# Two adaptive-gain sums in PSUM columns of their own, and a SyncE wait a few lines later

## The edit

Of `hg`'s two blocks in a turn, the first (b=0) is summed into `pss[:, 3, 496:504]`, the second stays in 504:512. VectorE reads the second block of the turn before at p=14 of the next turn rather than at p=3, beside the first block, which it reads at p=14 as before; the same holds for `qa`'s last block, read in `hg`'s first turn. TensorE's waits on `ada_out` at p=4 and before the first block's sum ask for one block less. In SyncE's queue the wait for all earlier gate steps (for `hg`, those of `qa`, since the slots are shared) stands just before the job's first gate load and no longer at the start of the job's first turn; `hg`'s first gate load is issued at p=0, after the raw load of that position.

```diff
--- before.py
+++ after.py
@@ -539,6 +539,8 @@
             def load_gate(j, i, k):
 
                 s, b = k % j.ring, k // DT
+                if is_first(i) and j.a0 and k == 0:
+                    sp.wait_ge(gate_used, j.a0)
                 if k >= j.ring or not is_first(i):
                     sp.wait_ge(gate_used, j.a0 + i * len(j.ada) + k - j.ring + 1)
                 if not is_static(i):
@@ -547,8 +549,6 @@
                              ).then_inc(gate_in[s], 16)
 
             def job_turn(j, i, final):
-                if j.ada and is_first(i) and j.a0:
-                    sp.wait_ge(gate_used, j.a0)
                 if is_first(i) and j.name == "out":
                     sp.wait_ge(SH["lo"], HGH)
                 for p in range(j.n):
@@ -1149,10 +1149,10 @@
                     ins = nc.vector.scalar_tensor_tensor(acc[:, :], slots[s][:, :], ck, acc[:, :], ALU.mult, ALU.add)
                 ins.then_inc(gate_used, 1)
 
-            def gate_result(m):
+            def gate_result(m, b=0):
 
                 dve.wait_ge(ada_mm, m + 1)
-                nc.vector.tensor_tensor(mod[:, ds(m * 4 + 4 * ADA_FIRST, 4)], pss[:, 3, 504:512:2],
+                nc.vector.tensor_tensor(mod[:, ds(m * 4 + 4 * ADA_FIRST, 4)], pss[:, 3, 504 - 8 * b:512 - 8 * b:2],
                                         par[:, ds(m * 4 + 4 * ADA_FIRST + PAR["b_ada"][0], 4)], ALU.add).then_inc(ada_out, 1)
 
             def job(j, dest, after=None, side=None, peel=False):
@@ -1167,13 +1167,13 @@
                             hs = half_slot(j, p)
                             nc.vector.tensor_tensor(w_lo[:, hs, :, :], raw[:, slot_of(j, p), :, :],
                                                     w_hi[:, hs, :, :].bitcast(F32), ALU.subtract).then_inc(raw_used, 1)
-                        if j.ada and p == 3 and (j.name == "hg" or not is_first(i)):
+                        if j.ada and p == (14 if j.name == "hg" else 3) and (j.name == "hg" or not is_first(i)):
                             gate_result(j.m0 + j.blocks * i - 1)
                         if j.name in LATE and p == 3 and is_first(i):
                             gate_result(J[LATE[j.name]].m0 + J[LATE[j.name]].iters * J[LATE[j.name]].blocks - 1)
                         for b in range(j.blocks):
                             if sum_at(j, b) is not None and p == sum_at(j, b) + 1:
-                                gate_result(j.m0 + j.blocks * i + b)
+                                gate_result(j.m0 + j.blocks * i + b, j.name == "hg")
                         for k, a in enumerate(j.ada):
                             if a == p:
                                 gate_step(j, i, k)
@@ -1796,10 +1796,11 @@
             def mm(out_, l, r_, start=True, stop=True):
                 return nc.tensor.matmul(out_, l, r_, start=start, stop=stop)
 
-            def gate_sum(acc):
+            def gate_sum(acc, b=0):
 
                 for t in range(4):
-                    ins = mm(pss[:, 3, 504 + 2 * t:506 + 2 * t], acc[:, t * P:(t + 1) * P], ones[:, 0:2])
+                    o = 504 - 8 * b + 2 * t
+                    ins = mm(pss[:, 3, o:o + 2], acc[:, t * P:(t + 1) * P], ones[:, 0:2])
                 ins.then_inc(ada_mm, 1)
 
             def job(j, xs, ready=None, side=None, tile=lambda kk: kk):
@@ -1839,8 +1840,9 @@
 
                 def gate_block(j, i, b):
                     pe.wait_ge(gate_used, j.a0 + i * len(j.ada) + DT * (b + 1))
-                    pe.wait_ge(ada_out, j.m0 + j.blocks * i + b)
-                    gate_sum(GATES[j.name][0][i if j.name == "qa" else b])
+                    own = j.name == "hg" and b == 0
+                    pe.wait_ge(ada_out, j.m0 + j.blocks * i + b - own)
+                    gate_sum(GATES[j.name][0][i if j.name == "qa" else b], own)
                 turns(pe, j.iters, turn)
                 if j.name == "out":
                     gate_block(j, j.iters - 1, j.blocks - 1)
@@ -1971,7 +1973,7 @@
                         mm(pss[:, 1, :], C_("rope_swap"), proj[:, ds(2 * b, 2), :].rearrange("p a s -> p (a s)")
                            ).then_inc(S1["qswap"], 1)
                     if p == 4:
-                        pe.wait_ge(ada_out, 2 * b + J["hg"].m0)
+                        pe.wait_ge(ada_out, 2 * b + J["hg"].m0 - 1)
                         pe.wait_ge(S1["lo"], b + 1)
                         pe.wait_ge(S1["qr"], b + 1)
                         pe.wait_ge(S1["kv_now"], b + 1)
```

## What the kernel has to compute

```python
mod = (c @ w_ada[l] + b_ada[l])[:, None, :]
shift1, scale1, gate1, shift2, scale2, gate2 = jnp.split(mod, N_MOD, axis=-1)
h = rmsnorm(x, g_pre_mix[l]) * (1.0 + scale1) + shift1
proj = h @ w_in[l]
q_a, k_a, v_a, q_h, f_h, i_h, g_h, gate_a, gate_h = jnp.split(proj, splits, axis=-1)
...
y_a = sliding_window_attention(qa, ka, va, attn_sinks[l]) @ w_attn_proj[l]
...
x = x + gate1 * rmsnorm(y, g_post_mix[l])
h = rmsnorm(x, g_pre_ffn[l]) * (1.0 + scale2) + shift2
...
x = x + gate2 * rmsnorm(y, g_post_ffn[l])
```

## Baseline

| | before |
|---|---|
| median of 3 runs (lowest to highest) | 2724.86 us (2722.4 to 2725.21) |
| the profiled execution, its time | 2723.09 us |
| its span | 2721.2 us |
| PE busy | 2595.9 us (95%) |
| DVE busy | 1821.9 us (67%) |
| ACT busy | 1317.3 us (48%) |
| mean granted TensorE clock | 0.974 |

### One profiled run, no edit

How to read it: one execution, slowest core, us unless ns; L and a number is a source line. 1 busy time by engine, 2 the same in 40 slices (tenths; PEclk the granted TensorE clock), 3 DMA queues, 4 the chain that set the end, 5 groups by cost and what they waited for, 6 DMA issues and landing times.

```text
span 2721.2 us, 42007 instructions
## 1 busy us (share of the span) xinstructions
PE 2595.9 (95%) x15018; PEld 2251.5 (83%) x15018; DVE 1821.9 (67%) x2222; ACT 1317.3 (48%) x1701; POOL 31.0 (1%) x36
## 2 busy tenths in 40 slices
PE   5889989999997999999999989999999999999997
PEld 4778878888786888888888868888888888888886
DVE  6879997778767555677555555556567774477764
ACT  1435555566444444434444445545555554455542
POOL 0000000000000000000000000020000000000000
PEclk8689999999998999999999999999999999999999
DMA  9888984555584666698666554554555556555564
GB/s 372 315 282 294 305 289 131 164 154 157 181 280 126 188 186 187 221 305 271 186 186 188 182 155 148 171 164 145 162 178 185 185 185 201 186 170 185 188 202 135
DMA packets 491944, 550.70 MB, mean 202 GB/s; under 512 B 18776, under 2 KB 448864, under 8 KB 491840
## 3 DMA queue, kind: packets, MB, share of 16 engines
q1 hardware_dynamic: 489840, 542.10, 62.4%
q0 software_dynamic: 2000, 7.22, 0.9%
HBM read 547.14 MB, written 2.11 MB: 202 GB/s over the span
## 4 chain that ended last, share of the span: by engine, by line
PE 79%; DVE 9%; issue 5%; ACT 3%; DMA 2%; SPq 1%; DVEq 0%; ACTq 0%; POOL 0%
PE psg L1797 73%; PE pss L1797 5%; DVE w_lo L1168 2%; DVE gate_acc_mix L1149 2%; ACT w_hi L657 2%; DMA raw<-in_w_in 1%; DVE first_acc L1246 1%; SPq L521 1%; DMA stage<-in_w_ada 0%; DVE proj L1132 0%; DMA raw<-in_w_out 0%; DVE Pq L1376 0%; ACT X L738 0%; ACT sq L738 0%; PE pss L1985 0%
## 5 line engine op out<-in xcount | busy, mean ns | idle before, releaser
L1797 PE MATMUL psg<-X,w_hi 128*128 128x512 f32 x4512 | 1607.8, 402 | 27.9 <-issue 14.7
L1168 DVE TENSOR_TENSOR w_lo<-raw,w_hi 128x1024 fp32r<-128x1024 f32 x832 | 1010.0, 1229 | 701.7 <-ACT w_hi L657 692.0
L657 ACT ACTIVATE w_hi<-raw 128x1024 fp32r<-128x1024 f32 x832 | 867.7, 1056 | 891.8 <-PE psg L1797 847.7
L1797 PE MATMUL psg<-X,w_lo 128*128 128x256 f32 x4512 | 1250.8, 282 | 0.0
L1797 PEld LDWEIGHTS psg<-X,w_hi 128*128 128x128 f32 x4512 | 848.3, 190 | 227.3 <-issue 19.4
L1797 PEld LDWEIGHTS psg<-X,w_lo 128*128 128x128 f32 x4512 | 860.5, 191 | 13.9 <-issue 1.4
L1797 PE MATMUL psg<-hid,w_hi 128*128 128x512 f32 x1664 | 584.7, 395 | 0.2 <-issue 0.2
L1797 PE MATMUL psg<-hid,w_lo 128*128 128x256 f32 x1664 | 458.6, 279 | 0.0
L1797 PEld LDWEIGHTS psg<-hid,w_hi 128*128 128x128 f32 x1664 | 309.6, 188 | 70.9 <-issue 0.5
L1797 PEld LDWEIGHTS psg<-hid,w_lo 128*128 128x128 f32 x1664 | 312.3, 188 | 3.9
L642 ACT ACTIVATE half<-psg 128x512 f32<-128x512 f32 x205 | 119.3, 582 | 10.3 <-PE psg L1797 10.1
(11 more groups left out here) (297 smaller groups left out, 1578.1 us busy)
## 6 DMA issues: line engine op xcount, KB each, us to landing
raw<-in_w_in SPq DMA_DIRECT2D x212, 512.0 KB, 4.4
raw<-in_w_ffn_in SPq DMA_DIRECT2D x176, 512.0 KB, 3.9
raw<-in_w_up SPq DMA_DIRECT2D x176, 512.0 KB, 5.0
raw<-in_w_ffn_out SPq DMA_DIRECT2D x88, 512.0 KB, 4.6
raw<-in_w_down SPq DMA_DIRECT2D x88, 512.0 KB, 4.6
gate_w_mix<-in_w_ada SPq DMA_DIRECT2D x160, 256.0 KB, 5.2
stage<-in_w_ada SPq DMA_DIRECT2D x64, 512.0 KB, 10.3
raw<-in_w_out SPq DMA_DIRECT2D x64, 512.0 KB, 3.6
```

The lines of the kernel that those rows point to most:

```text
L657: nc.scalar.activation(w_hi[:, half_slot(j, p), :, :], raw[:, slot_of(j, p), :, :], ACT.Copy).then_inc(hi_ready, 1)
L1168: nc.vector.tensor_tensor(w_lo[:, hs, :, :], raw[:, slot_of(j, p), :, :], w_hi[:, hs, :, :].bitcast(F32), ALU.subtract).then_inc(raw_used, 1)
L1797: return nc.tensor.matmul(out_, l, r_, start=start, stop=stop)
```

## On the chip

Run time stayed within half a per cent, down by 0.31%.

The changed kernel takes 2715.45 us (median of 7 runs, 2713.73 to 2716.08) against 2724.85 us (7 runs, 2721.76 to 2726.42) of the kernel before: 9.4 us less by the medians. The ratio is 0.9969 with a 95% interval of 0.996 to 0.9978. The profiled execution spans 2713.7 us against 2721.2.

A forecast was written before the change was run, and what follows sets the result against it. In hg TensorE and VectorE wait for each other in turn; behind it TensorE bounds the kernel. First turn 5 us plus turns two to four 3 us: 2725 - 8 = 2717 us, range 2712.5 to 2721.5 us.

The forecast's parts named there:

- Where the change acts: In hg, TensorE's masking matmul at p=4 waits four times for VectorE's store of mod, 9.6 us in all; that goes.
- all of it stays: Behind hg the kernel is bound by TensorE, so what is gained in hg, 8 us, stays to the end.
- The earlier raw load: In hg's first turn, following loads and qr come about 1.4 us earlier, so nearly the whole 5.6 us stall goes.
- The first turn: In hg's first turn, the 5.6 us stall and slow scores go, but VectorE then limits; 5 us gained.
- the 1 to 2 us in the prediction: In hg's first turn, a further 1 to 2 us of slow scores may go once the idle time before them goes.
- VectorE's backlog: In hg's first turn, VectorE's own queued work holds its next work after the scores until about 201 without the stall.
- Turns two to four: In hg's later turns, waits of 1.3 us each go, VectorE's late load may swallow some; 3 us together.
- it might end slower: Loads bunch at some 300 GB/s, VectorE's attention steps come at worse places; about 2731 us, chance of slower 0.03.

## Review

### Why the prediction was right, and where a step of it missed

**The main cause.** The kernel got 9.4 us faster (2715.45 us against 2724.85) because TensorE no longer waits at p=4 of each `hg` turn for VectorE to store the small block of `mod`. That wait was 9.6 us in four pieces (5.6, then 1.2 to 1.4 three times) and is zero after. Measured side by side, the kernel with the columns and the late read alone, SyncE's wait put back, took 2714.98 us against 2714.61 for the whole change and 2723.75 before. With only SyncE's wait moved it took 2721.99 us, a ratio of 0.9997 with an interval that holds 1, and TensorE still waited 4.42 us at the same place.

**Where the change acts: right; that all of it stays: not quite.** The prediction said that the wait stands on the path that sets the end and that everything gained in `hg` stays, as TensorE bounds what follows. From the end of `qa`'s last gate step to the start of `m1`, the job behind `hg`, the trace is 9.34 us shorter. From `m1` to the end it is 1.3 us longer, and 2.4 to 3.2 us longer in the traces of the three other kernels with the new columns; why stays open.

**The earlier raw load: a step that fell short.** The prediction let the raw load that SyncE issues earlier pull the following loads, and with them the rotary result `qr`, forward by 1.4 us in the first turn, so that nearly the whole stall of 5.6 us would go. The load was indeed issued at 172.24 instead of 180.66, but the next chunk (chunk 5 of `hg`) was copied at 188.17 against 188.16 and `qr` started at 193.04 against 193.03; 1.20 us of the stall stayed, now on `qr`. The two executions differ ahead of that: set against `qa`'s last gate step, which ended 0.54 us later in the trace after, chunk 5 came 0.5 us sooner, and over the six traces that were taken, four with the load early and two with it late, 1.2 us. So the shift was of the right order, but what it brings is small: with SyncE's wait alone moved the time changed by an amount that eleven runs do not tell from nothing. The load of chunk 5 still stood behind `qa`'s last gate step and two gate loads; it was issued 1.48 us after that step before and 0.87 us after it in the changed kernel, and then took 6.0 and 6.1 us.

**The first turn: 5 us forecast, 3.8 measured; the limit named rightly and put too early.** The masking matmuls did run faster without the stall before them, 0.81 us instead of 1.46, and the score matmuls 1.58 us instead of 2.94: 2.0 us together, the upper end of the 1 to 2 us in the prediction. TensorE's chunks after the scores restarted at 196.24 instead of 201.83. The prediction expected VectorE's backlog to hold the gain at about 201. VectorE's timelines, before and then after:

```profile
200.61 1.53 DVE L1149 SCALAR_TENSOR_TENSOR gate_acc_mix<-gate_w_mix,par,gate_acc_mix 128x512 f32<-128x512 f32 x2
206.32 1.23 DVE L1168 TENSOR_TENSOR w_lo<-raw,w_hi 128x1024 fp32r<-128x1024 f32 x1 [4.18 <-ACT w_hi L657]
```

```profile
200.55 1.53 DVE L1149 SCALAR_TENSOR_TENSOR gate_acc_mix<-gate_w_mix,par,gate_acc_mix 128x512 f32<-128x512 f32 x2
202.51 1.23 DVE L1168 TENSOR_TENSOR w_lo<-raw,w_hi 128x1024 fp32r<-128x1024 f32 x1 [0.43 <-ACT w_hi L657]
```

In both kernels VectorE's queue was full without a gap from 189.26 to 202.1 us, not to 201, and that could be read from the trace before. Its next work moved from 206.32 to 202.51, 3.8 us, which is the 3.76 us by which the turn got shorter. The last 0.43 us are a wait for ScalarE, whose copy after the scores moved from 205.23 to 201.44. That copy stood behind a table load (199.60 to 200.88) and an activation (200.90 to 201.53), and these had themselves waited for VectorE's sum, which began at 198.82: here too it was VectorE's backlog that held, by way of ScalarE. The table load took 1.28 us. The Trainium skill, ScalarE: Activation LUTs, section "What ACT_TABLE_LOAD costs", gives about 1283 ns for the instruction; the trace agrees. The 1.8 us that TensorE was ahead beyond the 3.8 came back as idle time: in the first turn its transposes waited 2.43 us for the probabilities, where they had waited 0.38. With the columns alone the scores came later and the score matmuls took 2.91 us, and the turn was as long as with the whole change, 52.96 us: in this turn TensorE had time to spare.

**Turns two to four: 3 us forecast, 5.05 measured.** This term was sized too small. The prediction took 1.3 us each, 4 us, and took 1 us off for VectorE. Nothing was taken off: the second and third turn gave 1.46 and 1.52 us for waits of 1.34 and 1.41. With the three later waits put back and only the first turn freed, the second and third turn were as long as before to 0.04 us, and the kernel took 2719.01 us, 4.4 us more than the whole change. VectorE had room: in the second turn it stood idle 2.08 us before the chunk that it splits after TensorE's scores, waiting for TensorE through ScalarE, and 0.62 us after; the difference is the 1.46 us of the turn. Of the 2.07 us of the last stretch 1.2 us are the wait; the other 0.9 us are busy time of TensorE that differs as much between traces of kernels with the same instructions there.

**The sum.** Forecast were 5 + 3 = 8 us, of that all for the columns and the earlier load together; the trace has 0.5 + 3.8 + 5.05 = 9.3 up to `m1`. Two errors, the first turn 1.2 us too high and the later turns 2 us too low, cancelled in part, and the 1.3 us and more that went again behind `hg` stood at nothing in the prediction. So it is partly luck that the time lay only 1.5 us under the forecast. The forecast that it might end slower, as bunched loads put VectorE's attention steps in worse places, did not come about, though loads in 178 to 242 us did move 308 GB/s after and 295 before.

### What to carry to other kernels

A small read that shares a PSUM bank with large work can cost the engine with the large work much more than its own time: here four stores of 0.16 us on VectorE held TensorE for 9.6 us, because they stood in VectorE's queue behind other work, the first of them behind 8 us without a gap. Where nobody needs its result soon, move it to a place in the turn where the bank's writer has passed anyway, and give what must live longer columns of its own. When a wait goes, look for the next thing in line on each engine (here `qr`, then the rest of VectorE's queue): the gain is the distance to that, not the wait. And loading one chunk earlier moves the next one little, if its load still stands behind the same condition: here 8.4 us for the one and about 1.2 us for the other.

### What the runs showed of the hardware that was not expected

After a stall TensorE's clock can fall, and in which execution it does and for how long varies. Three cases:

- In the last stretch of `hg`, with the same stall of 5.6 us in it and the same instructions, TensorE's clock averaged 0.73, 0.74 and 0.89 in the 15 us around it in the traces of three kernels, and the stretch took 61.66, 61.71 and 59.21 us.
- In the first turn of the changed kernel the transposes of the probabilities ran 1.53 us at a clock of 1.00 behind 2.43 us of idle time in one trace, and 2.39 us at 0.60 behind 2.25 us in another trace of the same kernel. The shorter stall was the one that the clock fell behind.
- At the scores of the first turn, behind 5.61 us of idle time, the clock was 0.50 and the masking and score matmuls took 2.0 us longer than behind 1.20 us, where it was 1.00. Behind 2.66 us, with the columns alone, the masking matmuls still took 0.81 us and the score matmuls 2.91 instead of 1.58.

So a stall can cost TensorE more than itself. Whether the kernel pays for it depends on who sets the pace: in the first turn VectorE did, and the 1.3 us of slower scores in the last case did not lengthen the turn.
